# Two homes for the convolution's output, and halo projections one chunk later

**Trace summary.** How to read it: one execution, slowest core, us unless ns; L and a number is a source line. 1 busy time by engine, 2 the same in 40 slices (tenths; PEclk the granted TensorE clock), 3 DMA queues, 4 the chain that set the end, 5 groups by cost and what they waited for, 6 DMA issues and landing times.

```text
span 2067.9 us, 33428 instructions; the slowest of 8 cores (2056.9 to 2067.9 us)
## 1 busy us (share of the span) xinstructions
PE 1998.9 (97%) x10784; PEld 984.0 (48%) x10784; DVE 1297.7 (63%) x1870; ACT 984.0 (48%) x1856; POOL 145.0 (7%) x231
## 2 busy tenths in 40 slices
PE   5899999999999999989999999999899999999998
PEld 3554555455444555534445555554444444444443
DVE  3446556655635465468887888788665675566563
ACT  4332342234101111148998888888753444345331
POOL 1000000000141133000000000000000000000000
PEclk9999999999999999999999999999999999999999
DMA  9785654564295787641115121214654534543333
GB/s 221 181 229 176 218 187 149 177 223 169 86 207 177 210 232 208 178 152 50 49 52 148 37 88 52 88 47 109 168 187 158 182 139 159 183 155 148 147 129 136
DMA packets 80919, 309.68 MB, mean 150 GB/s; under 512 B 8176, under 2 KB 42096, under 8 KB 56688
## 3 DMA queue, kind: packets, MB, share of 16 engines
q1 hardware_dynamic: 74992, 269.79, 37.9%
q0 software_dynamic: 5760, 37.75, 10.6%
HBM read 242.63 MB, written 102.50 MB: 167 GB/s over the span
## 4 chain that ended last, share of the span: by engine, by line
PE 89%; DMA 5%; DVE 3%; issue 1%; ACT 1%; SPq 0%; DVEq 0%; POOLq 0%; ACTq 0%; POOL 0%
PE bank L898 52%; PE bank L999 21%; PE bank L986 5%; PE bank L907 3%; DMA xin<-xs 2%; PE bank L945 2%; PE bank L953 2%; PE bank L935 2%; DMA hc_d<-hcs 1%; DMA ws<-wsl 1%; PE bank L973 1%; PE bank L974 1%; DMA hx_d<-S 1%; PE bank L926 1%; PE bank L925 1%
## 5 line engine op out<-in xcount | busy, mean ns | idle before, releaser
L898 PE MATMUL bank<-hT,ws 128*128 128x512 bf16 x5376 | 1202.3, 381 | 16.1 <-DVE ag L1369 6.6
L898 PEld LDWEIGHTS bank<-hT,ws 128*128 128x128 bf16 x5376 | 524.2, 98 | 634.6 <-issue 31.4
L1104 ACT ACTIVATE th<-bank 128x512 f32<-128x512 f32 x200 | 116.0, 580 | 611.9 <-PE bank L898 578.3
L999 PE MATMUL bank<-ws,mixC 128*128 128x512 bf16 x1024 | 241.9, 379 | 0.4 <-DVE mixC L1472 0.4
L999 PE MATMUL bank<-ws,mixM 128*128 128x512 bf16 x1024 | 241.9, 379 | 0.0
L1173 ACT ACTIVATE junk<-r 128x512 bf16<-128x512 f32 x128 | 79.9, 624 | 283.9 <-DVE r L1483 256.6
L1483 DVE TENSOR_TENSOR r<-r,bank 128x512 f32<-128x512 f32 x128 | 86.9, 684 | 128.0 <-PE bank L999 127.1
L999 PEld LDWEIGHTS bank<-ws,mixC 128*128 128x128 bf16 x1024 | 100.1, 98 | 121.5 <-issue 0.9
L999 PEld LDWEIGHTS bank<-ws,mixM 128*128 128x128 bf16 x1024 | 100.2, 98 | 120.8
L1309 DVE SCALAR_TENSOR_TENSOR hst<-th,bank 128x512 bf16<-128x512 f32 x64 | 43.8, 685 | 178.7 <-ACT th L1104 178.7
L1115 ACT ACTIVATE P<-sc,nm 128x385 bf16<-128x385 f32 x256 | 154.8, 609 | 2.6 <-DVE nm L1392 1.1
(11 more groups left out here) (109 smaller groups left out, 1858.8 us busy)
## 6 DMA issues: line engine op xcount, KB each, us to landing
xin<-xs SPq DMA_DIRECT2D x32, 1024.0 KB, 8.6
ws<-wsl POOLq DMA_DIRECT2D x32, 1024.0 KB, 14.0
hT<-ht_d SPq DMA_DIRECT2D x16, 2048.0 KB, 12.4
r<-xs SPq DMA_DIRECT2D x32, 1024.0 KB, 5.3
y<-r SPq DMA_DIRECT2D x32, 1024.0 KB, 3.8
ht_d<-hT SPq DMA_DIRECT2D x8, 2048.0 KB, 6.6
xn_d<-xn SPq DMA_DIRECT2D x24, 512.0 KB, 4.5
xt<-xn_d SPq DMA_DIRECT2D x96, 128.0 KB, 4.2
```

The source lines that it names most:

```text
L898: ins = e.matmul(pb[:, 0:n], lhsT=w3[:, k, col:col + 128], rhs=src[:, k, t0:t0 + n], start=(k == 0), stop=(k == 15))
L999: ins = e.matmul(pb[:, :], lhsT=(mixC, mixM)[kh][j % 2][:, k, blk * 128:blk * 128 + 128], rhs=w8[:, k, :], start=(kh == 0 and k == 0), sto ...
L1104: e.activation(out=t[:, 0:n], in_=banks[bank_of[key]][:, c0:c0 + n], func=AF.Tanh, scale=0.5).then_inc(done, 1)
```

**Timings so far.**

| of the profiled execution | |
| --- | --- |
| its own time; span of its slowest core (core 6) | 2069.5 us; 2067.9 us |
| spans of the eight cores | 2056.9 to 2067.9 us |
| TensorE matmul (PE) busy | 1998.9 us, 97% |
| VectorE (DVE), ScalarE (ACT), GpSimd (POOL) busy | 63%, 48%, 7% |
| DMA, mean | 150 GB/s |
| landing of a weight slot, median; of a row block of y | 14.0 us; 3.8 us |
| eight projections in a row from 866.30 us (end of wave 1) | 27.79 us |

**Computes.**

```python
h = rms_norm(x, norm_g)
c_val, c_glu, c_gate, q, k, v, a_gate = split(h @ w_in)
q, k = apply_rope(q, pos), apply_rope(k, pos)
u = c_val * sigmoid(c_glu)
conv = silu(layer_norm(depthwise_conv(u, w_dw) + b_dw)) @ w_pw * silu(c_gate)
attn = banded_sink_attention(q, k, v, sink) * silu(a_gate)     # |q - k| <= 128
y = rms_norm(x + concat(conv, attn) @ w_out, final_norm_g)
```

**Modification.** The halo's key and value projections move from behind step 1 of tile 0 to behind the first GLU chunk (step 2), on every engine. ScalarE's squares of x stand behind the copies and tanhs of their step instead of ahead of them. Two of the four x tiles of tile 0 are transposed one step later. Two stores of `hT` are put off by some steps. `hcs` gets a second home, in the ring's slot 9, so that weight slot 19 is loaded only when the last block's store has landed, and slots 20 and 21 behind it. In the last tile of wave 1 the store of block 6 is issued ahead of the other loads. The last row block of y is scaled and stored in two halves.

```diff
-        return {1: [4, 5], 2: [6], 4: [7], 6: [8], 8: [9]}.get(s, [])
+        return {1: [4, 5], 3: [6], 5: [7], 6: [8], 8: [9]}.get(s, [])
...
+HALO = (0, 2)
...
-        hcs = at("hcs", Z + 75264, [128, 4096], BF16)
+
+        hcs = [at("hcs0", Z + 75264, [128, 4096], BF16), at("hcs1", RING_BASE + 9 * 8192, [128, 4096], BF16)]
...
+                if n < 31:
+                    e.dma_start(out=y[128 * n:128 * n + 128, :], in_=r[b][:, :]).then_inc(y_out[b], 16)
+                else:
+                    e.dma_start(out=y[128 * n:128 * n + 128, 0:1024], in_=r[b][:, 0:1024]).then_inc(y_out[b], 16)
+                    e.wait_ge(fin_done, n + 2)
+                    e.dma_start(out=y[128 * n:128 * n + 128, 1024:2048], in_=r[b][:, 1024:2048]).then_inc(y_out[b], 16)
...
-                if (j >= 1 and s == 8 or (j, s) == (0, 9)) and j + 1 < NT:
+                if j >= 1 and s == 8 and j + 1 < NT:
                     store_ht(j + 1)
                 if (j, s) == (0, 7):
                     load_cs0(1)
+                if (j, s) == (0, 9):
                     store_ht(0)
+                if (j, s) == (1, 2):
+                    store_ht(1)
...
             for j in range(NT):
+                if j == NT - 1:
+                    store_hc(j - 1)
                 load_ht(j + 1)
                 if j == NT - 1:
                     load_cs2(0)
                     load_cs2(1)
                     e.wait_ge(halo_out, 64)
                     load_win(0)
-                if j > 0:
+                elif j > 0:
                     store_hc(j - 1)
...
                 if j == NT - 1:
-                    e.wait_ge(hc_out, 16 * 7)
+                    e.wait_ge(hc_out[0], 64)
+                    e.wait_ge(hc_out[1], 48)
                     e.wait_ge(pe_unit, unit_value[("cg", NT - 1, 5)])
                     e.dma_start(out=hcp[:, 0:7, :], in_=hc_d[0, :, 0:7, :]).then_inc(hcp_in, 16)
...
             for j in range(NT):
-                if j < 6:
+                if j < 5:
                     e.wait_ge(pe_unit, unit_value[("cg", j, 0)])
                     load_w(14 + j)
                 if j == NT - 1:
+                    e.wait_ge(hc_out[1], 64)
+                    e.wait_ge(hcp7_in, 16)
+                    load_w(19)
                     load_w(20)
                     load_w(21)
...
                     project(("glu", j, s - 2), wt, 128, hT[j % 2], 0, 512)
+                    if (j, s) == HALO:
+                        e.wait_ge(ht_done, 12)
+                        for kc in range(2):
+                            project(("kh", kc), weights(0), 128 * kc, hTe, 0, 256)
+                        value_blocks(("vh",), weights(1), hTe, 0)
                     if j == 0:
                         glu_halo(s - 2, wt)
...
             for j, s in W0_ORDER:
-                for n in scaled_fronts(j, s):
-                    rms_square(n)
                 if s == 0:
...
+                for n in scaled_fronts(j, s):
+                    rms_square(n)
                 for n in scaled_fronts(j, s):
                     rms_scale(n)
...
                 e.wait_ge(cve_done, 8 * c + 8)
-                e.wait_ge(hc_out, 16 * c)
+                if c >= 2:
+                    e.wait_ge(hc_out[c % 2], 16 * (c // 2))
+                elif c == 1:
+                    e.wait_ge(pe_unit, unit_value[slot_last_fill(9)])
...
-                e.scalar_tensor_tensor(out=rb[:, :], in0=rb[:, :], scalar=s, in1=gfin[:, :], op0=ALU.mult, op1=ALU.mult).then_inc(fin_done, 1)
+                for c0, c1 in ((0, 2048),) if n < 31 else ((0, 1024), (1024, 2048)):
+                    e.scalar_tensor_tensor(out=rb[:, c0:c1], in0=rb[:, c0:c1], scalar=s, in1=gfin[:, c0:c1], op0=ALU.mult, op1=ALU.mult).then_inc(fin_done, 1)
```

More of the change, by code:

```diff
@@ L155, in tensor_order @@
             o.extend([("val", j, s - 2), ("glu", j, s - 2)])
+            if (j, s) == HALO:
+                o.extend([("kh", 0), ("kh", 1), ("vh",)])
             if j == 0:
@@ L160, in tensor_order @@
                 front(n)
-        if (j, s) == (0, 1):
-            o.extend([("kh", 0), ("kh", 1), ("vh",)])
     for j in range(NT):
@@ L224, in th_order @@
             o.append(("glu", j, s - 2))
+            if (j, s) == HALO:
+                o.extend([("kh", 0), ("kh", 1)])
             if j == 0:
                 o.append(("vgh", s - 2))
-        if (j, s) == (0, 1):
-            o.extend([("kh", 0), ("kh", 1)])
     for j in range(NT):
@@ L400, in build_nc @@
         cg_out = [sem(f"cg_out{i}") for i in range(2)]
-        hc_out = sem("hc_out")
+        hc_out = [sem(f"hc_out{i}") for i in range(2)]
         win_in = [sem(f"win_in{i}") for i in range(2)]
@@ L642, in store_y @@
                 e.wait_ge(fin_done, n + 1)
-                e.dma_start(out=y[128 * n:128 * n + 128, :], in_=r[b][:, :]).then_inc(y_out[b], 16)
+                if n < 31:
[4 more added lines that the diff above has]
+                    e.dma_start(out=y[128 * n:128 * n + 128, 1024:2048], in_=r[b][:, 1024:2048]).then_inc(y_out[b], 16)
             load_x(0)
@@ L696, in store_hc @@
                 e.wait_ge(trb_done, 4 * (c + 1))
-                e.dma_start(out=hc_d[:, :, c, :].rearrange("t p x -> p t x"), in_=hcs[:, :].rearrange("p (t x) -> p t x", t=NT)).then_inc(hc_out, 16)
+                e.dma_start(out=hc_d[:, :, c, :].rearrange("t p x -> p t x"), in_=hcs[c % 2][:, :].rearrange("p (t x) -> p t x", t=NT)).then_inc(hc_out[c % 2], 16)
             for j in range(NT):
+                if j == NT - 1:
+                    store_hc(j - 1)
                 load_ht(j + 1)
@@ L714, in _ @@
                     e.wait_ge(trb_done, 4 * j + 1)
-                    e.dma_start(out=hcp[:, 7, :], in_=hcs[:, 0:512]).then_inc(hcp7_in, 16)
+                    e.dma_start(out=hcp[:, 7, :], in_=hcs[j % 2][:, 0:512]).then_inc(hcp7_in, 16)
                     store_hc(j)
@@ L719, in _ @@
                 load_hx(j + 2)
-            e.wait_ge(hc_out, 128)
+            e.wait_ge(hc_out[1], 64)
             load_win(1)
@@ L776, in _ @@
             for b in range(3):
-                e.wait_ge(y_out[b], 16 * len(r_users[b]))
+                e.wait_ge(y_out[b], 16 * (len(r_users[b]) + (1 if b == rbuf(31) else 0)))
         @block.gpsimd
@@ L863, in _ @@
             e.wait_ge(hcp_out, 16)
-            e.wait_ge(hcp7_in, 16)
             for L in range(22, NSLOT):
@@ L1021, in _ @@
                         transpose_x(n)
[L1022 to L1026, removed]
             for j in range(NT):
@@ L1206, in _ @@
                     half_tanh(("glu", j, s - 2), 0, 512, glu_tanh)
+                    if (j, s) == HALO:
+                        for kc in range(2):
+                            swap_halves(("kh", kc), 256)
+                        v_copy(("vh",), vhst[:, :, :])
                     if j == 0:
                         half_tanh(("vgh", s - 2), 32, 32, glu_tanh)
[L1209 to L1212, removed]
+                for n in scaled_fronts(j, s):
+                    rms_square(n)
                 for n in scaled_fronts(j, s):
@@ L1349, in conv_back @@
                 e.wait_ge(cve_done, 8 * c + 8)
-                e.wait_ge(hc_out, 16 * c)
+                if c >= 2:
+                    e.wait_ge(hc_out[c % 2], 16 * (c // 2))
+                elif c == 1:
+                    e.wait_ge(pe_unit, unit_value[slot_last_fill(9)])
                 for i in range(4):
-                    e.transpose(out=hcs[:, 1024 * i:1024 * i + 1024].rearrange("p (v t) -> p v t", t=32),
+                    e.transpose(out=hcs[c % 2][:, 1024 * i:1024 * i + 1024].rearrange("p (v t) -> p v t", t=32),
                                 in_=ys[:, :, 32 * i:32 * i + 32].rearrange("p a v -> p v a")).then_inc(trb_done, 1)
@@ L1517, in _ @@
                     glu(j, s - 2)
+                    if (j, s) == HALO:
+                        e.wait_ge(csh_in, 32)
+                        for kc in range(2):
+                            rope(("kh", kc), 256, csh, khst[:, kc, :], krope_done)
                     if j == 0:
@@ L1527, in _ @@
                     gain(j + 1, s - 6)
[L1528 to L1531, removed]
             for c in range(8):
```

**After the run.** The kernel now needs 0.96% less time.

The changed kernel takes 2049.76 us (2049.51 to 2051.69) against 2069.86 us; the ratio is 0.9904 (95% interval 0.989 to 0.9919), 20.1 us faster.

What follows compares the result with a forecast made beforehand. TensorE is busy for 97% of the span, so only its gaps can be won. The terms 6 + 3 + 7 + 0.5, some 16 us of 2070.1, give about 2054 us, range 2046 to 2064.

Steps and rivals of the forecast that it cites:

- The halo term: Start of tile 0: moving halo projections behind the first GLU chunk closes gaps of 3.74 and 2.31 us; 6 us won.
- The weight term: Last chunks but one: postponed stores leave DMA to the late weight load; 3 of 6 us counted as won.
- The conv end: End of conv stage: second home starts block 7 some 15 us earlier, block 6's store lands sooner; 7 us.
- The last store: Kernel's end: splitting the last store gives about 0.5 us.
- The way to slower: Conv end: weights 19 to 21 wait for block 7's store, 20 us lost, about 2075 us; chance of slower 0.04.

**Why the prediction was right, and where it was too small.**

The forecast was 2054 us (2046 to 2064); 2049.76 us were measured. The main cause of the 20.1 us: three waits that stood ahead of TensorE in the first tile and one at the end of the conv stage are closed or shortened, and with those of the first tile the spells at lower clock behind them. Between the slowest cores, 19.4 us apart, the first tile gave 12.2 us and the end of the conv stage 5.8 us.

**The halo term was too small: this step was mis-sized.** The prediction counted the two gaps ahead of the halo work, 3.74 + 2.31 us, as 6 us. They closed, though 1.2 us of new waits (0.38 + 0.83) came up at the x transposes just ahead. What it left out is that the halo matmuls themselves ran slowly behind the gaps, at a mean granted clock of 0.68 and 0.70: the two groups took 5.32 and 5.18 us, and take 3.66 us each at full clock, 3.2 us more. It had counted this very effect for the late weights in the next sentence. The term is 6.05 - 1.2 + 3.2 = 8 us on the slowest core; on others the second gap was 1.66 to 4.46 us, and on three the group behind it was not slowed. With the halo work alone put back, the wait (2.75 us) and one slow group (5.25 us) returned and the kernel took 2055.16 us. With the squares and x tiles alone put back, ScalarE stood 13.70 us before x with the copies of v behind it, TensorE waited 5.87 us for a bank that such a copy empties, and the kernel took 2053.42 us. So both moves were needed for the whole gain. The Trainium skill says that ScalarE's queue is strictly first in, first out ("PSUM — Partial Sum Buffer", section "Engine vs sequencer instructions"); the trace of this last run agrees, with 13.70 us before the square and the copies, whose input was ready at 48.9 us, right behind it at 62.77.

**The weight term had the right size; its cause was not shown.** Of a 3.28 us wait and 2.74 us of slow matmuls behind it the prediction counted 3 us as won, and expected a new wait of 1 to 3 us. Before, the waits among the chunks were 1.48 + 3.28 + 0.15 us with 2.74 us of slow matmuls; after, 2.83 + 0.83 us with 1.29. That is 7.65 - 4.95 = 2.7 us won, and the new wait is the one of 2.83 us. The granted clock went to 0.50 behind the old gap. "TensorE: Matmul & The Clock Gate" of the Trainium skill (section "What's actually happening") describes the cold state, after the engine has been idle, as a gate that passes 4 of 8 clock pulses; the trace agrees on the level, 0.50. The prediction gave the two postponed stores as the reason, and that was not shown: with them alone put back the kernel took 2050.2 to 2055.7 us, and the median core began the convolution no later (614.8 us against 616.2). As far as the runs show, the size of this term was luck.

**The conv end: the place was right, one part of the mechanism wrong.** The prediction counted 7 us of TensorE's gaps; 5.8 us were won between the last conv matmul and the first scores on the slowest cores, 5.5 on the median core. It took part of the 3.8 and 1.8 us for the gate with it, and these did not move. It also said that the squares need blocks 0 to 7 back, so that an earlier store would help. The data were not what was late: they had landed by 889.8 us, and the squares began at 898.41. Before, VectorE stood 15.86 us before block 7's transposes, its gate products behind them held ScalarE's tanhs for 18.07 us, and the squares stood behind those. With all of this part taken back, the wait for the squares was 7.6 us again and the kernel took 2055.73 us. With the two homes kept and block 6's store put back behind the loads, it took 2050.59 us; with weight slots 20 and 21 early as well, and the store landing after 25 us as before, 2049.62 us. So the second home, with slot 19 late in its place, wins this part by itself, through VectorE's queue and ScalarE's behind it. With one home and the store early the kernel took 2057.26 us, but lost by a new wait, 5.73 us for the first hT; the wait for the squares was 2.6 us, so whether an early store could have won this part without the second home stays open.

**The last store** gave 0.9 us where 0.5 was counted.

**The way to slower did not come about.** The prediction feared that weight slots 19 to 21, asked for only behind block 7's store, would come some 20 us late. Slots 19 to 21 were asked for at 875.82 us, only 12.3 us after block 7's store was issued at 863.48, not 25.6. TensorE had no wait for weights there.

The sum by rows on the slowest cores is 0.8 + 0.4 (the head, and the first projection's matmuls, which the change does not touch) + 8 + 2.7 + 5.8 + 0.9 = 18.6 of the 19.4 us between the spans. The four terms of the forecast thus come to 17.4 us where it had 16.5. The 1.2 us at the head are scatter between cores, and luck: the keys begin at 31.75 to 33.68 us on the eight cores before and at 31.98 to 33.55 us after. Of the start, the two parts put back one at a time cost 5.4 and 3.7 us; how the rest is shared between the stores and the interplay of the parts stays open.

**What to carry to other kernels.**

Price a gap of TensorE by the gap and by the matmuls behind it: compare their duration with that of the same group elsewhere, on other cores too, and look at the granted clock of the stretch. Where an engine stands in front of a transfer, ask what stands behind it in its queue, and what stands behind that in the next engine's; here a wait for a buffer, whose data were not what the next step lacked, cost 6 us two queues further on. And a second buffer need only pay at one place: seven blocks out of eight never waited for it.

**What the runs showed of the hardware that was not expected.**

The granted clock does not tell of the first projection. In the kernel before, from 36.0 to 39.6 us TensorE did 10 matmuls in 3.60 us, and the row says 1.00; from 122.4 to 126.0 us it did 9 in 3.59 us, and the row says 0.50. The first stretch was as slow as the one at the lower level, while its row says full clock, so the duration of a group is the surer sign there; what slowed it stays open. On cores 0, 1 and 3 the same 32 matmuls took 7.07 us.

A gap of the same size slows the matmuls behind it on one core and not on another. In the kernel before, the second halo group took 5.18 us behind a wait of 2.31 us on core 6, with 0.50 granted from 63.4 to 66.0 us; on core 7 it took 3.65 us behind a wait of 3.36 us, with 1.00 granted.

The waits on DMA in the first tile differ from core to core in one program. Before, TensorE's waits for weights were 3.3 us on core 2 and 11.5 us on core 0; after, 1.7 to 7.1 us. The slowest core's span fell by 19.4 us where the median span of the eight fell by 16.4 (2061.2 to 2044.8 us), and the spans lie within 7.5 us where they lay within 11.0. That the weights are what brought the cores together was not shown.
